# One-core encoder trunk: chunk products in split precision, and another order at the end of the last unit

**Profile.** One profiled execution on the slowest core, in us unless ns is written; L12 is line 12 of the kernel. 1 busy time (PEld: TensorE's weight loads), 2 busy tenths in 40 slices (PEclk: granted clock), 3 DMA queues, 4 the chain that ended last, 5 costly groups with the idle time before them and its releaser, 6 DMA issues.

```text
span 1027.3 us, 15469 instructions
## 1 busy us (share of the span) xinstructions
PE 952.3 (93%) x5005; PEld 770.0 (75%) x5006; DVE 618.6 (60%) x968; ACT 435.5 (42%) x646; POOL 268.1 (26%) x306
## 2 busy tenths in 40 slices
PE   4899999999999799999959999999999999999892
PEld 3498777779999677777647778888888788777671
DVE  5624067775343766666678886565547565575754
ACT  5321244442233222232135774545445654564661
POOL 2300000000000010001025875323316544463523
PEclk8799999999999889999968999999999999999996
DMA  7432111112203912122559999688668887797774
GB/s 276 112 82 68 49 38 29 34 41 73 83 22 123 321 59 78 67 78 97 196 188 318 358 360 380 216 263 251 194 235 251 270 296 204 257 334 250 211 244 181
DMA packets 86290, 184.55 MB, mean 180 GB/s; under 512 B 8371, under 2 KB 29056, under 8 KB 86242
## 3 DMA queue, kind: packets, MB, share of 16 engines
q1 hardware_dynamic: 76114, 153.55, 42.8%
q0 software_dynamic: 9984, 29.84, 11.2%
q10 hardware_dynamic: 144, 0.52, 0.2%
HBM read 151.93 MB, written 31.40 MB: 178 GB/s over the span
## 4 chain that ended last, share of the span: by engine, by line
PE 80%; DVE 9%; issue 4%; ACT 3%; DMA 1%; POOL 1%; DVEq 0%; POOLq 0%; ACTq 0%
PE PS L1686 21%; PE PS L1688 20%; PE PS L1687 20%; PE PS L1846 5%; PE PS L1949 2%; DVE WP L557 1%; PE PS L1931 1%; DVE WL L1488 1%; PE PS L1916 1%; PE PS L1917 1%; PE PS L1818 1%; PE PS L1804 1%; PE PS L1778 1%; PE PS L1694 1%; PE PS L1693 1%
## 5 line engine op out<-in xcount | busy, mean ns | idle before, releaser
L1488 DVE TENSOR_TENSOR WL<-RAW,WH 128x2048 fp32r<-128x2048 f32 x94 | 214.0, 2290 | 93.5 <-ACT WH L1016 91.1
L1016 ACT ACTIVATE WH<-RAW 128x2048 fp32r<-128x2048 f32 x96 | 183.9, 1916 | 27.7 <-PE PS L1688 19.9
L1686 PE MATMUL PS<-WH,XH 128*128 128x512 f32 x400 | 164.4, 411 | 5.6 <-DVE XL L1552 2.4
L1688 PE MATMUL PS<-WH,XL 128*128 128x512 f32 x400 | 157.4, 394 | 0.0
L1687 PE MATMUL PS<-WL,XH 128*128 128x512 f32 x400 | 157.0, 393 | 0.0
L773 POOL TENSOR_TENSOR dst<-dst,stat 128x4 f32<-128x4 f32 x8 | 8.1, 1014 | 351.4 <-DVE dst L1451 351.4
L1686 PEld LDWEIGHTS PS<-WH,XH 128*128 128x128 f32 x400 | 75.7, 189 | 24.0 <-issue 10.5
L781 POOL TENSOR_TENSOR stat<-stat 128x1 f32<-128x1 f32 x92 | 68.0, 747 | 97.8 <-ACT YB L1094 78.7
L1688 PEld LDWEIGHTS PS<-WH,XL 128*128 128x128 f32 x400 | 75.6, 189 | 16.8
L1687 PEld LDWEIGHTS PS<-WL,XH 128*128 128x128 f32 x400 | 76.0, 190 | 13.5
L1686 PE MATMUL PS<-HNH,WP 128*128 128x512 f32 x208 | 84.5, 406 | 0.8 <-issue 0.8
(11 more groups left out here) (324 smaller groups left out, 1781.5 us busy)
## 6 DMA issues: line engine op xcount, KB each, us to landing
RAW<-in_w_gate_dram SPq DMA_DIRECT2D x32, 1024.0 KB, 9.3
RAW<-in_w_up_dram SPq DMA_DIRECT2D x32, 1024.0 KB, 9.9
RAW<-in_w_down_dram SPq DMA_DIRECT2D x32, 1024.0 KB, 5.1
wraw<-in_w_in_dram SPq DMA_DIRECT2D x22, 512.0 KB, 4.6
XT<-in_x_dram SPq DMA_DIRECT2D x8, 512.0 KB, 9.4
vo_dram<-vo SPq DMA_DIRECT2D x16, 256.0 KB, 2.2
wout<-in_w_out_dram SPq DMA_DIRECT2D x4, 1024.0 KB, 8.0
VM<-vo_dram SPq DMA_DIRECT2D x16, 256.0 KB, 5.3
```

The costliest lines, as they stand in the source:

```text
L1016: A(WH[:, d % SPLITS, :], RAW[:, j, :], ACT.Copy).then_inc(s_whi, 1)
L1488: V.tensor_tensor(WLS[d % SPLITS][:, :], RAW[:, TURN[d][1] if d else 0, :], WH[:, d % SPLITS, :].bitcast(fp32), ALU.subtract).then_inc(s_w ...
L1686: mm(bank, ah, bh, start=start, stop=False)
L1688: return mm(bank, al, bh, start=False, stop=stop)
```

**Timings so far.**

| what | before |
|---|---|
| time, median of 3 | 1027.35 us |
| the profiled execution's own time | 1029.11 us |
| its span | 1027.3 us |
| TensorE matmul busy | 952.3 us (93%) |
| VectorE busy | 618.6 us (60%) |
| ScalarE busy | 435.5 us (42%) |
| GpSimd busy | 268.1 us (26%) |
| granted TensorE clock, mean | 0.959 |
| L1846, mLSTM rows times output weights (128 records) | 57.6 us busy |

**Reference program.**

```python
hn = rmsnorm(x, norm_mix)
z = hn @ w_in + b_in                        # 1024 x 2824
mq, mk, mv, mo, mi, mf, aq, ak, av = split(z)
q, k = split(silu(causal_conv(concat(mq, mk), conv_qk)))
hm = mlstm_chunkwise(q, k, mv, mi, mf)      # 4 heads of 128
hm = sigmoid(mo) * rmsnorm_per_head(hm) * mlstm_norm
ha = swa_sink_attention(aq, ak, av, bias, sinks)   # 8 heads of 64, window 128
x = x + concat(hm, ha) @ w_out              # 1024 x 1024
xn = rmsnorm(x, norm_ffn)                   # router: top 1 of 4 groups, top 2 of its 4 experts
for e in range(16):
    y = (silu(xn @ w_gate[e]) * (xn @ w_up[e])) @ w_down[e]
    x = x + combine[:, e:e + 1] * y
out = rmsnorm(x, norm_final)
```

**Patch.** The mLSTM rows of chunks 1 to 7 and their output weights are split into high and low parts (`HTH`, `HTL`, `WMH`, `WML`), and their product is made in three float32r passes; chunk 0 stays in fp32. The buffer of normed rows `xnb` becomes single. At the start of the chunk stage, chunk 0's attention rows are split within step j = 31, and some waits and small operations move. The exponents of the next chunk are computed before the wait for GpSimd's power. In the last unit TensorE adds the gathered rows by a product with the identity ahead of the down products; ScalarE squares, and VectorE scales, from PSUM. The factor 0.5 of silu moves into the gates. GpSimd drains once after its last gathers. The diff, cut to its core:

```diff
-        hT = at("hT", hn_at, [P, H, S])
-        xnb = at("xnb", hn_at + 16 * KB, [P, 2, D])
+        HTH = at("HTH", hn_at, [P, H, P], f32r)
+        HTL = at("HTL", hn_at + 2 * KB, [P, H, P], f32r)
+        hT0 = at("hT0", hn_at + 2 * KB, [P, H, P])
+        xnb = at("xnb", hn_at + 20 * KB, [P, D])
+        AQH0 = at("AQH0", hn_at + 20 * KB, [P, A_PAIRS, P], f32r)
...
-        woh_late = at("woh_late", biasb_at, [P, 2, D], f32r)
+        woh_late = at("woh_late", hn_at + 12 * KB, [P, 2, D], f32r)
+        WMH = [at("WMH0", hn_at + 4 * KB, [P, 2, D], f32r), at("WMH1", biasb_at, [P, 2, D], f32r)]
+        WML = at("WML", ring_at, [P, 4, D], f32r)
...
+        def last_rows(hf):
+            return PS[:, 1:4:2, :] if hf else PS[:, 4:6, :]
...
+            pool.drain()
...
+            def decays(s):
+                act.wait_ge(s_arg, s + 1)
+                A(arg[:, :, :], arg[:, :, :], ACT.Exp).then_inc(s_e, 1)
+
+            def scales(s):
+                for h in range(H):
+                    last = A(ibc[:, h, :], PS[:, 0, P * h:P * h + P], ACT.Exp, bias=rbc[:, h, s:s + 1])
+                last.then_inc(s_i, 1)
+
+            def attention_hi(c):
+                if c >= 2:
+                    act.wait_ge(s_wo, 2 * c - 2)
+                A(high_rows(c).rearrange("p (k j) w -> p k (j w)", k=2), aqT[:, :, c, :], ACT.Copy).then_inc(s_aqh, 1)
...
+                if j == 32:
+                    decays(0)
+                    act.wait_ge(s_o, NQ)
+                    scales(0)
+                    output_hi(1)
...
+                    if j == 31:
+                        act.wait_ge(s_job, NJ)
+                        attention_hi(0)
...
+                    if s >= 2:
+                        act.wait_ge(s_wo, 2 * s - 2)
+                    A((hT0 if s == 1 else HTH)[:, :, :], PS[:, 3, :].rearrange("p (a b) -> p a b", a=4),
                       ACT.Copy).then_inc(s_hte, 1)
...
-                    if c >= 2:
-                        act.wait_ge((s_xnst0, s_xnst1)[c % 2], 16 * (c // 2))
-                    A(xnb[:, c % 2, :], VM[:, c, 0:D], ACT.Square, accum_out=stat[:, c:c + 1]).then_inc(s_ss2, 1)
+                    if c >= 1:
+                        act.wait_ge((s_xnst1, s_xnst0)[c % 2], 16 * ((c + 1) // 2))
+                    A(xnb[:, :], VM[:, c, 0:D], ACT.Square, accum_out=stat[:, c:c + 1]).then_inc(s_ss2, 1)
...
+                if s == 1:
+                    act.wait_ge(s_wout, 32)
+                    act.wait_ge(s_mog, 8)
+                    for i in range(2):
+                        A(WMH[i][:, :, :], wout[:, 2 * i:2 * i + 2, :], ACT.Copy).then_inc(s_wmh, 1)
...
-                        last = A(YB[:, 1, 512 * half:512 * half + 512], PS[:, 1 + 2 * half, :], ACT.Copy, scale=0.5)
+                        last = A(YB[:, 1, 512 * half:512 * half + 512], PS[:, 1 + 2 * half, :], ACT.Copy)
...
-            for n, hf in enumerate((1, 0)):
-                act.wait_ge(s_fz, NT + n + 1)
-                square(NT + n, rows_[:, hf, :])
+            act.wait_ge(s_dn1, u + 1)
+            act.wait_ge(s_f2a, NT)
+            A(halves(fjunk[:, :]), last_rows(1), ACT.Square, accum_out=sum_of(NT)).then_inc(s_f2a, 1)
+            act.wait_ge(s_wused, 6 * u + 6 + SPLITS)
+            act.wait_ge(s_f2a, NT + 1)
+            A(halves(fjunk[:, :]), last_rows(0), ACT.Square, accum_out=sum_of(NT + 1)).then_inc(s_f2a, 1)
...
+                if j == 31:
+                    dve.wait_ge(s_job, NJ)
+                    V.memset(V1[:, :, :, P:VW], 1.0)
+                    attention_lo(0)
+                    dve.wait_ge(s_cole, 3)
+                    exponents(0)
+                if 25 <= j < 32:
+                    output_gate(j - 25)
...
+            def split_out_rows(half):
+                w = slice(512 * half, 512 * half + 512)
+                for i in range(2):
+                    dve.wait_ge(s_wmh, i + 1)
+                    V.tensor_tensor(WML[:, 2 * i:2 * i + 2, w], wout[:, 2 * i:2 * i + 2, w],
+                                    WMH[i][:, :, w].bitcast(fp32), ALU.subtract)
...
+                    output_gate(7)
+                    dve.wait_ge(s_wr, 80)
+                    V.tensor_tensor(wr[:, :, :], wr[:, :, :], nfc.unsqueeze(2).to_broadcast([P, KD, 20]),
+                                    ALU.mult).then_inc(s_conv, 1)
+                if s == 2:
+                    dve.wait_ge(s_wo, 1)
+                    split_out_rows(0)
...
+                if s == 2:
+                    split_out_rows(1)
+                if 2 <= s <= NT:
+                    dve.wait_ge(s_hte, s)
+                    V.tensor_tensor(HTL[:, :, :], PS[:, 3, :].rearrange("p (a b) -> p a b", a=4),
+                                    HTH[:, :, :].bitcast(fp32), ALU.subtract).then_inc(s_htl, 1)
...
                     V.tensor_scalar(dst[:, 3, :], dst[:, 5, :], 1.0 / P, EPS, ALU.mult, ALU.add).then_inc(s_ms2, 1)
+                    if s + 1 < NT:
+                        exponents(s + 1)
...
-            V.tensor_tensor(comb[:, :, :], oh1[:, :, :], gm[:, 4, :].unsqueeze(2).to_broadcast([P, NT, NE]), ALU.mult)
-            link(V.tensor_tensor(part[:, :, :], oh2[:, :, :], gm[:, 5, :].unsqueeze(2).to_broadcast([P, NT, NE]),
-                                 ALU.mult))
+            V.scalar_tensor_tensor(comb[:, :, :], oh1[:, :, :], 0.5,
+                                   gm[:, 4, :].unsqueeze(2).to_broadcast([P, NT, NE]), ALU.mult, ALU.mult)
+            link(V.scalar_tensor_tensor(part[:, :, :], oh2[:, :, :], 0.5,
+                                        gm[:, 5, :].unsqueeze(2).to_broadcast([P, NT, NE]), ALU.mult, ALU.mult))
...
-            def last_rows(n, hf):
-                if hf:
-                    dve.wait_ge(s_dn1, u + 1)
-                    y = PS[:, 1:4:2, :]
-                else:
-                    dve.wait_ge(s_wused, 6 * u + 6 + SPLITS)
-                    y = PS[:, 4:6, :]
-                row = rows_[:, hf, :].rearrange("p (a b) -> p a b", a=2)
-                V.scalar_tensor_tensor(row, y, 0.5, row, ALU.mult, ALU.add).then_inc(s_fz, 1)
...
-                scale(NT + n, rows_[:, hf, :])
+                dve.wait_ge(s_f3, NT + n + 1)
+                V.scalar_tensor_tensor(halves(rows_[:, hf, :]), last_rows(hf), rstd_of(NT + n), halves(nfin),
+                                       ALU.mult, ALU.mult).then_inc(s_f4, 1)
...
-            pe.wait_ge(s_oe, NQ)
...
-                    last = mm(PS[:, 5 + half, :], hT[:, k, P * c:P * c + P], wout[:, k, cols_],
-                              start=False, stop=(k == 3))
+                    if c == 0:
+                        last = mm(PS[:, 5 + half, :], hT0[:, k, :], wout[:, k, cols_], start=False, stop=(k == 3))
+                    else:
+                        last = split3(PS[:, 5 + half, :], HTH[:, k, :], HTL[:, k, :],
+                                      WMH[k // 2][:, k % 2, cols_], WML[:, k, cols_], False, k == 3)
...
+                    if s >= 3:
+                        pe.wait_ge(s_htl, HTL_BASE + s - 1)
...
+            def add_rows(hf, alone=False):
+                for half in range(2):
+                    mm(down_bank(hf, half), ident, rows_[:, hf, 512 * half:512 * half + 512], start=True, stop=alone)
+
             last_hidden(u, 0, 1)
             last_hidden(u, 1, 0)
+            pe.wait_ge(s_gath[0], 16 * n_loop + 64)
+            with pe.If(second > 0):
+                add_rows(1)
+            with pe.If(second < 1):
+                add_rows(1, alone=True)
+            pe.wait_ge(s_ye, 2 * u + 2)
+            add_rows(0)
```

More of the change, by code:

```diff
@@ L307, in build, with halves @@
         nfc = stat[:, 52:60]
+        def last_rows(hf):
+            return PS[:, 1:4:2, :] if hf else PS[:, 4:6, :]
+        def halves(ap):
+            return ap.rearrange("p (a b) -> p a b", a=2)
         def tile_of(i):
@@ L342, in build @@
         s_wout = semaphore("s_wout")
+        s_wmh = semaphore("s_wmh")
         s_xr0 = semaphore("s_xr0")
@@ L418, in build @@
         s_hte = semaphore("s_hte")
+        HTL_BASE = 2 * H - 1
+        s_htl = s_silu
         s_woh = semaphore("s_woh")
@@ L527, in store_xn @@
             sp.wait_ge(s_xn, c + 1)
-            sp.dma_start(xn_dram[c * P:(c + 1) * P, :], xnb[:, c % 2, :]).then_inc((s_xnst0, s_xnst1)[c % 2], 16)
+            sp.dma_start(xn_dram[c * P:(c + 1) * P, :], xnb[:, :]).then_inc((s_xnst0, s_xnst1)[c % 2], 16)
         wg8_if = wg8[:, :, :].rearrange("p k (c b) -> p k c b", c=2)
@@ L586, in logits_bank, with high_rows @@
             return 4 if c == NT - 1 else 7
+        def high_rows(c):
+            return AQH0[:, :, :] if c == 0 else AQH[:, c % 2, :, :]
         def row_columns(c):
@@ L1026, in _ @@
                     act.wait_ge(s_ht, s)
-                    A(hT[:, :, P * (s - 1):P * s], PS[:, 3, :].rearrange("p (a b) -> p a b", a=4),
+                    if s >= 2:
+                        act.wait_ge(s_wo, 2 * s - 2)
```

(65 more changed lines are left out.)

**After the run.** The edit saved 1.1% of the run time.

The changed kernel takes 1016.85 us, the median of four runs (1013.59 to 1017.79), against 1027.58 (1026.7 to 1028.9) for the kernel before, timed beside it: a ratio of 0.9889, 95% interval 0.9875 to 0.9904, so 1.1% faster. Its profiled execution took 1016.96 us with a span of 1014.9 us at a mean granted clock of 0.959, before 1029.11 and 1027.3 at 0.959.

The account below looks back on a forecast made before the run. TensorE was taken to set the chunk stage's time, busy for all 20.80 us of a steady step. The terms -9.4 - 3 - 2.3 + 0.5 + 1.5 = -12.7 us gave 1014.6 us, range 1010 to 1020.

Parts of the forecast that it names:

- Split product: Chunk stage, mLSTM product: twelve passes take 2.76 us against 3.43 in fp32, 14 x 0.67 = 9.4 us gained on the path.
- Start of the stage: Chunk stage's start: TensorE's 2.84 us wait for chunk 0's low part shortened by earlier splitting and a dropped wait, about 2 us gained.
- Exponents ahead of GpSimd's power: First two steps of the chunk stage: exponents computed during the wait for GpSimd's power, another 1 us gained.
- Weight rows split on VectorE: Step 2 of the chunk stage: about 4.6 us of VectorE work, which may stall TensorE by some 0.5 us.
- The last unit's rows: End of kernel: VectorE's 2.35 us row additions go to TensorE, last rows move from 1016.9 to about 1014.6, 2.3 us gained.
- Single buffer of normed rows: Late chunk stage: chunk 6's square waits for chunk 5's store behind 4 MB of expert weights, 1 to 2 us lost.
- The other side: Chunk stage: low-part subtraction and single buffer lengthen seven steps by 1.2 us each; +5.1 us, 1032.5 us; chance of slower 0.03.

**Why the prediction was right in its total and wrong in its largest term.**

The forecast was 1014.6 us in a range of 1010 to 1020; the kernel takes 1016.85. The main cause of the gain is not the split product, though. It is made at the two ends: about 4 us by the earlier start of the chunk stage (by a pair of runs), about 2 in its first two steps (read from traces, and put down to the earlier exponents), and 5.7 from the last hidden transposes to the end by GpSimd's drain and the last unit's rows together; the drain alone was 2.9 us in a run of its own. With the split product alone put back to fp32 the kernel took 1015.08 us, no more than with it.

- **Split product, forecast -9.4 us: wrong.** The step that failed was "seven chunks of two halves give 14 x 0.67 us, all on the path", at a clock taken as constant. The work did shrink: a step at full clock took 19.40 us instead of 20.80. But most of the steady steps met a stretch at half clock of 1.6 us, and three in a row came out at 21.00, 21.00 and 22.60 us. Five stretches stood in the steady steps against one before. 5 x 1.40 = 7.0 us of work gained less 4 x 1.6 = 6.4 us of clock is 0.6; the traces show 0.67 from the first product of 129 columns of chunk 2 to that of chunk 7. The other four halves, 2.7 us, weren't on the path either: three of them stand ahead of the product that ranks the tokens within an expert, and TensorE waited 2.82 us there for the router's choice, against 0.41 before. With filler passes that made the steps 20.80 us again, one stretch was left and 9.7 us of extra work cost 2.0 us. In every steady step that met a fall it stands within the sixteen records of 20 columns or about 1 us behind them, and these follow the transposes and the products of 129 columns in each step. That the shorter step meets the fall more often is what the traces show (13 stretches in three kernels with such steps, 3 in five with the longer ones); whether by when the narrow products fall, or by their larger share of the step, is not shown. The Trainium skill, page "TensorE: Matmul & The Clock Gate", section "Part 1: The HAM clock gate (the "warmup" mystery)", says that the clock gate follows how busy TensorE has been, and that its monitor isn't restarted with the kernel, so the number of slow products varies from run to run. The traces agree with two levels: the granted clock of a slice in these stretches is 0.50 (1.2 GHz), otherwise 1.00 (2.4 GHz). The changed kernel's four executions, at mean clocks of 0.957 to 0.969 and 4.2 us apart, fit a number of slow products that varies. The busy time of the profile is not what the gate followed, though: it read 21.00 of 21.00 us where the clock fell. What the monitor does between executions no run shows.
- **Start of the stage, forecast -2 us for splitting chunk 0's attention rows earlier and dropping a wait: right in kind, too small.** The pause of 2.84 us is gone, but so is what it did to the clock: after the pause the twelve passes ran at 0.43 us each, now at 0.24. Chunk 0's first product of 129 columns starts 5.07 us earlier. With the product in fp32, putting back the wait for the last attention copy, and with it a pause of 3.14 us, made the kernel 4.0 us slower (1019.08 against 1015.08). With the split product the same wait cost nothing (1015.23): the trace has the loss of 4.4 us at chunk 0 made up by three fewer stretches at half clock.
- **Exponents ahead of GpSimd's power, forecast -1 us: right in kind.** From the end of chunk 0's key products to the transposes of its rows 7.31 us passed instead of 8.34; over the first two steps, in runs with one half-clock stretch each, it is 1.9 us, read between the kernel before with the drain added and the changed one with the fp32 product. No run undid the exponents alone, and other small operations moved there too, so that it is theirs is argued, not shown.
- **Weight rows split on VectorE, forecast +0.5 us for a stall: didn't come.** The subtractions took 4.8 us in step 2, near the 4.6 forecast, but from chunk 2 to chunk 3 a step took 17.63 us against 19.01 with the product in fp32, 1.4 less, as two halves should give.
- **The last unit's rows, forecast -2.3 us because TensorE would end before VectorE has done the tiles: right in number only beside the drain.** From the last hidden transposes to the end the kernel with the drain alone took 30.6 us, the one with the whole change 28.3: 2.3 us. But with the drain taken out of the changed kernel it took 33.0, against 34.1 before, so by themselves the rows gave 1.1. The additions on TensorE waited until about 990 us for the gathered rows. Without the drain VectorE then had its tiles done and stood idle for 1.56 us until TensorE's rows were there. With the drain the tiles come 2.3 us later, and TensorE's delay is hidden behind them. That the forecast size came out is luck.
- **The drain, not in the sum: missed.** The forecast put it at nothing, without a word. GpSimd's drain after its last gathers holds back the final norm's first power by 2.3 us, which cancels the gain just named, and takes 5.5 us from the end, where the engines' meeting lasted 5.7 us and now 0.2. The drain alone in the kernel before gave 1023.88 us against 1026.81. The Trainium skill, page "PSUM — Partial Sum Buffer", section "Engine vs sequencer instructions", says that a drain waits for the engine to go fully idle. The traces agree: GpSimd's next operation, the power, came 13.18 us after its last issue, at 994.09, though a gathered row was in use at 990.05. That the meeting at the end was waiting for work on GpSimd's side is inferred from the two kernels without the drain (5.7 us) and the six with it (0.2 us); what that work is, no run shows.
- **Single buffer of normed rows, forecast +1 to +2 us: right in kind, if anything too small.** The store of chunk 5 took 9.72 us behind the expert weights and held back the next square, and the router's choice after it. From chunk 7's first product of 129 columns to the product that ranks the tokens it took 27.19 us, 26.89 before, with 3 x 0.67 = 2.0 us less work in between: an estimate of 2.3 us. No run put the second buffer back. This is also where the last halves of the split product went.
- **The other side** (VectorE and the stores in front of TensorE, every step longer) didn't come: TensorE is busy for the whole of each step, with VectorE at 14.6 us.

The sum came out near by luck: the 9.4 us of the split product, of which at most 0.7 came, were made up by 2 to 3 us more at the start, 3 of the drain and the exponents' second microsecond. The range held by such offsets, not by the reasoning on its largest term.

**What to carry to other kernels.**

Where TensorE is never idle but its work is uneven, work taken out need not be time taken out: look at the granted clock by short slices before and after, and time a version padded to the old length. An idle gap ahead of wide products can cost more than its own length: here 2.84 us of idling came with twelve passes at 0.43 us instead of 0.24. Look at the last microseconds of the span after the last transfer: if GpSimd issued many transfers, a drain in one of its idle stretches may take several of them away, as it took 5.5 us here. And when two changes touch the same stretch, undo each alone: what the rows were worth (1.1 or 2.3 us) hung on the drain.

**What the runs showed of the hardware that wasn't expected.**

- The program's end waited 5.7 us in the two kernels where GpSimd hadn't drained since its last gathers, and 0.2 us in the six where it had; the two scatters after the drain didn't bring the wait back.
- GpSimd's first operation behind the drain came about 14 us after the last gather was issued (979.97 to 994.09; 13.4 to 14.2 in the six kernels), 4 us beyond the first use of the gathered rows.
- TensorE's granted clock fell to one half though the table shows it busy for the whole stretch: 21.00 of 21.00 us at 0.92. Busy time alone doesn't tell whether the clock holds.
- The same wait, put back ahead of the chunk stage's first product, cost 4.0 us where the steps held 20.8 us of work, and nothing where they held 19.4.
